# Modulation rows of the MLA stages: multiplied on ScalarE, added on GpSimd

**Profiler page.** The page is one execution under the profiler, slowest core; times in us unless marked ns, Lnnn a source line. Parts: engine busy times, 40 slices in busy tenths (PEclk is TensorE's granted clock), DMA queues, the critical chain, the costliest instruction groups (busy, mean ns, idle before and its releaser), DMA issues.

```text
span 3006.8 us, 49670 instructions
## 1 busy us (share of the span) xinstructions
PE 2719.2 (90%) x20691; PEld 2600.9 (86%) x20691; DVE 1932.9 (64%) x2216; ACT 1258.5 (42%) x1431; POOL 1447.8 (48%) x1134
## 2 busy tenths in 40 slices
PE   3998789999985899999988999999779989789999
PEld 3998679999983899999985999999759989589998
DVE  6657867576558865766677665765776555684654
ACT  2444444444434444444455443444434433344443
POOL 0890849749577197494790098396380000000000
PEclk7999889999997899999988999999889989789999
DMA  7775548667663486676660487676535644134453
GB/s 276 255 255 170 187 144 276 234 206 256 220 207 118 142 267 234 211 256 219 218 218 1 161 266 245 205 263 224 173 132 178 203 147 141 56 113 140 142 182 124
DMA packets 357446, 576.23 MB, mean 192 GB/s; under 512 B 22271, under 2 KB 297914, under 8 KB 357178
## 3 DMA queue, kind: packets, MB, share of 16 engines
q1 hardware_dynamic: 357306, 574.29, 56.5%
HBM read 573.20 MB, written 1.05 MB: 191 GB/s over the span
## 4 chain that ended last, share of the span: by engine, by line
PE 66%; DVE 9%; POOL 6%; ACT 3%; issue 2%; DMA 1%; SPq 0%; POOLq 0%; DVEq 0%; ACTq 0%
PE ps L1795 55%; PE ps L1848 3%; POOL mod_acc L662 3%; POOL mod_w L657 2%; PE ps L1854 1%; DVE wlo L1110 1%; PE ps L2183 1%; ACT whi L700 1%; PE ps L1905 1%; DVE z L1263 1%; DMA raw<-in_diff_w_in_dram 1%; DVE z L1241 0%; PE ps L1998 0%; DVE z L1645 0%; DVE z L1524 0%
## 5 line engine op out<-in xcount | busy, mean ns | idle before, releaser
L1110 DVE TENSOR_TENSOR wlo<-raw,whi 128x2048 fp32r<-128x2048 f32 x387 | 969.5, 2508 | 627.9 <-ACT whi L700 626.7
L1795 PE MATMUL ps<-H_hi,whi 128*128 128x256 f32 x3840 | 1097.6, 286 | 41.3 <-issue 17.5
L1795 PE MATMUL ps<-H_lo,whi 128*128 128x256 f32 x3840 | 1092.5, 285 | 0.0
L1795 PE MATMUL ps<-H_hi,wlo 128*128 128x256 f32 x3840 | 1092.2, 284 | 0.0
L700 ACT ACTIVATE whi<-raw 128x2048 fp32r<-128x2048 f32 (+1 forms) x402 | 760.1, 1893 | 658.7 <-DMA raw<-in_ffn_w_in_dram 263.8
L662 POOL TENSOR_TENSOR mod_acc<-mod_acc,mod_w 128x512 f32<-128x512 f32 x450 | 802.6, 1811 | 0.0
L1795 PEld LDWEIGHTS ps<-H_hi,whi 128*128 128x128 f32 x3840 | 742.7, 193 | 48.2 <-issue 45.1
L1795 PEld LDWEIGHTS ps<-H_lo,whi 128*128 128x128 f32 x3840 | 742.8, 193 | 1.2 <-issue 1.0
L1795 PEld LDWEIGHTS ps<-H_hi,wlo 128*128 128x128 f32 x3840 | 742.5, 193 | 0.0
L1795 PE MATMUL ps<-A_hi,whi 128*128 (+1 forms) x1880 | 537.7, 286 | 21.2 <-DVE wlo L1110 21.2
L1795 PE MATMUL ps<-A_hi,wlo 128*128 (+1 forms) x1880 | 535.3, 285 | 0.0
(11 more groups left out here) (351 smaller groups left out, 2852.3 us busy)
## 6 DMA issues: line engine op xcount, KB each, us to landing
raw<-in_ffn_w_in_dram SPq DMA_DIRECT2D x176, 1024.0 KB, 5.5
mod_w<-in_w_mod_dram SPq DMA_DIRECT2D x180, 768.0 KB, 5.4
raw<-in_ffn_w_out_dram SPq DMA_DIRECT2D x88, 1024.0 KB, 4.9
raw<-in_w_gate_up_dram SPq DMA_DIRECT2D x22, 1024.0 KB, 5.1
raw<-in_ssm_w_in_dram SPq DMA_DIRECT2D x20, 1024.0 KB, 7.0
raw<-in_w_in_dram SPq DMA_DIRECT2D x14, 1024.0 KB, 5.0
raw<-in_diff_w_in_dram SPq DMA_DIRECT2D x12, 1024.0 KB, 7.6
raw<-in_w_down_dram SPq DMA_DIRECT2D x11, 1024.0 KB, 4.9
```

Of the source, the lines that this page charges most:

```text
L1110: tt(wlo[b % RAW][:, r], raw[b % RAW][:, r], whi[b % RAW][:, r].bitcast(F32), ALU.subtract).then_inc(w_lo, 1)
L1795: m = pe.matmul(out, l, r, start=first and i == 0, stop=last and i == 2, skip_group_check=rest)
```

**Old kernel.**

- time, median of 3 runs: 3006.1 us (3005.63 to 3016.19)
- span of the profiled execution: 3006.8 us (against the 3006.1 us median)
- busy: PE, PEld: 2719.2 us (90%), 2600.9 us (86%)
- busy: DVE, ACT, POOL: 1932.9 us (64%), 1258.5 us (42%), 1447.8 us (48%)
- chain that ended last: PE, DVE, POOL: 66%, 9%, 6%
- first MLA stage, second MLA stage: about 270 to 400 us, 2124 to 2252 us

**Reference program.**

```python
cond = jax.nn.silu(c)                                   # (1, 1024)
for i in range(DEPTH):                                  # DEPTH = 4
    mod = (cond @ w_mod[i] + b_mod[i]).reshape(-1, 3, 3, 1024)
    x = _sublayer(x, ffn_0, mod[:, 0], ...)
    x = _sublayer(x, (mla, diff, ssm, mla)[i], mod[:, 1], ...)
    x = _sublayer(x, ffn_1, mod[:, 2], ...)

def _sublayer(x, fn, mod_j, g, b, weight):
    shift, scale, gate = mod_j[:, 0, None, :], mod_j[:, 1, None, :], mod_j[:, 2, None, :]
    y = fn(x * (1 + scale) + shift)
    return _layernorm(DEEPNORM_ALPHA * x + weight * gate * y, g, b)

def _mla(h, ...):                                       # 8 heads
    cq, ckv, k_rope = split(h @ w_in)
    q, kv = rmsnorm(cq) @ w_q_up, rmsnorm(ckv) @ w_kv_up
    o = causal_softmax_attention(q, k, v)
    return o @ w_out
```

**Patch.** In the MLA stages ScalarE multiplies all sixteen half rows, at fixed places of its program: row 0 straight into `mod_acc`, the others in place. GpSimd only adds rows 1 to 7, and VectorE takes no part. The half rows are asked for earlier, one behind each weight block.

```diff
-MLA_DVE = 2
-        turns = [1, 1, 4, 4, 6, 7, 8, 9, 10, 11] + 6 * [12]
+        turns = [1, 1, 3, 3, 4, 5, 6, 7, 8, 9, 10, 11] + 4 * [12]
...
+        mod_scaled = [sem("mod_scaled0"), sem("mod_scaled1")]
...
 # gpsimd
+            def add_scaled(sub, k, half):
+
+                pool.wait_ge(mod_scaled[half], (DC - 1) * (sub // 9) + k)
+                pool.wait_ge(mod_used[half], DC * sub + k)
+                w, total = mod_w[:, half, :], mod_acc[:, half, :]
+                for i in range(0, MODU, PIECE):
+                    added = nc.gpsimd.tensor_tensor(total[:, i:i + PIECE], total[:, i:i + PIECE], w[:, i:i + PIECE], ALU.add)
+                added.then_inc(mod_used[half], 1)
...
-                for k in range(MLA_DVE if st.kind == "mla" else 0, DC):
+                for k in range(1 if st.kind == "mla" else 0, DC):
                     for half in range(2):
-                        modulate(sub, k, half)
+                        (add_scaled if st.kind == "mla" else modulate)(sub, k, half)
...
 # scalar
-            def attend(n, heads, scale, kind):
+            def attend(n, heads, scale, kind, between=lambda i: None):
...
                         turned(i - 2)
+                    between(i)
                     if i >= 4 and kind in ("mla", "xatt"):
                         rounded(i - 4)
...
+                sub = st.args[0] + 1
+
+                def scaled(u):
+                    k, half = u // 2, u % 2
+                    act.wait_ge(mod_loaded[half], 16 * (DC * (sub - 1) + k + 1))
+                    to, done = (mod_w, mod_scaled) if k else (mod_acc, mod_used)
+                    if k == 0:
+                        act.wait_ge(s["mod_sum"], sub)
+                    nc.scalar.activation(to[:, half, :], mod_w[:, half, :], ACT.Copy, scale=cond[:, k:k + 1]).then_inc(done[half], 1)
+
+                scaled(0)
+                scaled(1)
                 latent(0, 2)
                 convert(kv.b - 1)
                 latent_std(0, KVR)
                 latent(1, 2)
                 latent_hi(0, 0, 2)
+                scaled(2)
                 convert(kv.b)
                 latent(2, 1)
+                scaled(3)
                 convert(kv.b + 1)
                 keys(0)
                 latent_std(1, QR)
...
                 convert(q.b)
                 keys(1)
+                scaled(4)
                 values(1)
                 convert(q.b + 1)
+                scaled(5)
                 for j in range(q.n):
...
                     convert(q.b + j + 2)
-                attend(n, MLA_H, 192.0 ** -0.5, "mla")
+                    scaled(6 + j)
+                attend(n, MLA_H, 192.0 ** -0.5, "mla", lambda i: scaled(9 + i) if 1 <= i <= 6 else None)
                 projected(st)
...
 # vector
-            def modulate(sub, k, half):
...
-                    ts(mod_acc[:, half, :], w, cond[:, 0:1], None, ALU.mult).then_inc(mod_used[half], 1)
...
-                stt(mod_acc[:, half, :], w, cond[:, k:k + 1], mod_acc[:, half, :], ALU.mult, ALU.add).then_inc(mod_used[half], 1)
...
                 convert(kv.b - 1)
-                modulate(sub, 0, 0)
-                modulate(sub, 0, 1)
                 carry(st)
                 latent_n(0, 0, 2)
                 latent_lo(0, 0, 2)
                 convert(kv.b)
-                modulate(sub, 1, 0)
-                modulate(sub, 1, 1)
                 convert(kv.b + 1)
```

More of the change, by code:

```diff
@@ L1123, in convert_open @@
                 tt(wlo[b % RAW][:, r], raw[b % RAW][:, r], whi[b % RAW][:, r].bitcast(F32), ALU.subtract).then_inc((w_open, w_lo)[h], 1)
-            def modulate(sub, k, half):
[L1127 to L1130, removed]
-                    ts(mod_acc[:, half, :], w, cond[:, 0:1], None, ALU.mult).then_inc(mod_used[half], 1)
-                    return
-                dve.wait_ge(mod_used[half], DC * sub + k)
-                stt(mod_acc[:, half, :], w, cond[:, k:k + 1], mod_acc[:, half, :], ALU.mult, ALU.add).then_inc(mod_used[half], 1)
             def coefficients(sub, n):
@@ L1473, in dve_mla @@
                     nc.vector.memset(KRz[64 - 64 * i:128 - 64 * i, i, :], 0.0)
-                sub = st.args[0] + 1
                 convert(kv.b - 1)
-                modulate(sub, 0, 0)
-                modulate(sub, 0, 1)
                 carry(st)
```

**Estimate beforehand.** The modulation rows were taken to set the end of both MLA stages. About 21 us gained there, less 18 to 20 us given back through late weight blocks and rows, was to make 3002 us, range 2988 to 3015 us.

**Effect.** Slower: a run takes 0.83% more time than it did.

The kernel became slower: 3033.48 us (3032.74 to 3035.55) against 3005.86 us of the kernel before, measured beside it; the ratio is 1.0083, 95% interval 1.0062 to 1.0104. The forecast was 3002 us (2988 to 3015), no change beyond 0.5%.

The account below looks back on a forecast made before the run.

Parts of the forecast that it names:

- TensorE's wait at the end of both stages: End of both MLA stages: TensorE's idle time before the modulation rows' products, 7.43 and 5.93 us, would be freed.
- the overlapped residual: End of each MLA stage: VectorE would form the residual while TensorE still works, an estimated 4 us more per stage.
- the rows and the weight blocks would hold each other in the queue: Load queue, MLA stages: weight blocks wait behind half rows' additions, so the first exponential comes about 7 us later.
- the round of a buffer: Half-row buffers: 4.3 us to land, 1.45 to scale, 3.8 to add; 9.5 us for two units, about 4.8 each.
- the multiplications would cost attention about 3 us: Attention, each MLA stage: first exponential about 7 us later, last about 10 us later, as ScalarE runs in order.
- Given back per stage: Both MLA stages: late weight blocks and rows delay the last exponential about 10 us each, 18 to 20 us in all.
- Gained at the end: End of both MLA stages: 13.4 us of idle TensorE plus 4 us per stage from the residual, about 21 us.
- The rival that was named: Attention: six rows at 5.9 us a unit hold each head; 17 us late per stage, about 3022 us; slower side 0.13.

**Why the prediction was wrong.**

The main cause of the loss is that the load queue, which issues in order, now has a modulation row that waits for an addition ahead of each weight block. The conversions that ScalarE makes for the q projection and the first output blocks came late, and the first exponential of attention came 14.7 us later in the first MLA stage and 13.3 us in the second. When only the places of these loads were changed, and VectorE and GpSimd multiplied as before, it already came 9.0 us later in the first stage. With row 3 in a buffer of its own, so that those blocks stood behind no addition, the kernel took 3014.73 us, and the loss went from 0.83% to 0.20%. The second cause is the multiplications between the heads: with these back on GpSimd and nothing else changed it took 3024.79 us, and with both undone 3001.44 us, 0.33% (0.23 to 0.42) faster than before the change.

- **That TensorE's wait at the end of both stages would vanish: right.** 7.43 and 5.93 us of idle time went to none, and VectorE formed the residual while TensorE worked. From the start of the projection to the next stage the kernel gained 9.6 and 7.1 us; the forecast was about 10.7 us each, as the overlapped residual was put at 4 us and gave 2.0 and 1.0 us. GpSimd's earlier end, though, bought little of it. Its last addition ended at 389.38 us, but ScalarE rounded the sum only at 407.46, behind the conversion of the next stage's weights (a wait of 6.74 us for them). When only the places of asking were changed, the wait also vanished, since TensorE came 10.6 us later, and the next stage still began only 1.6 us later: the first 7 us of delay were free in the kernel before.
- **That the rows and the weight blocks would hold each other in the queue: right as a mechanism, half the size.** The forecast had the first exponential 7 us later; it was 14.7 and 13.3 us. The term that was mis-sized is the round of a buffer. It was counted as one half row landing, being scaled and being added, 4.3 + 1.45 + 3.8 = 9.5 us for two half rows. The measured rounds were 13.1 and 14.9 us. In program order ScalarE scales the row only after it has converted the weight block asked for behind it, so the round runs through that block: 0.4 us to ask for the row, 3.0 us to issue six loads, 3.2 us to land, 1.1 us to convert, 1.6 us to scale, 3.8 us to add make the 13.1 us. The two rounds were together 9.0 us longer than counted, and the first exponential missed its forecast by 7.7 us.
- **That the multiplications would cost attention about 3 us: too small.** Attention was 6.8 us longer in the first stage and 5.7 us in the second. In the first stage ScalarE waited 2.4 us (1.08 + 1.30 us) for rows that came late. The multiplication (1.56 us; 1.45 was estimated) stands ahead of the copy of the head's output, and VectorE waited 9.5 us instead of 3.7 us for these copies. With six of the sixteen multiplications, those between the heads, back on GpSimd the wait was 3.7 us again and attention took 26.4 us instead of 31.6, so 5.2 of the 6.8 us go with them; 1.6 us remain.
- **The sum.** Given back per stage: 20.5 and 17.9 us by the start of the projection, where 10 us were forecast. Gained at the end: 9.6 and 7.1 us. The difference, 10.9 + 10.8 = 21.7 us, is the measured loss in the two stages. The forecast's own terms (21 us gained, 18 to 20 us given back) make 3003 to 3005 us rather than 3002. The rival that was named (rows holding each head, 3022 us; by 21 us gained and twice 17 us given back it would be 3019) had the right sign, but put the loss into attention, where only a third of it arose.

What stays open: 2.1 us of the difference lie outside the two MLA stages, most of it (2.9 us) between them, in stages that the change leaves alone, and 0.8 us come back after the second. The kernel in which only the places of the loads were changed lost 0.22%, but in its profiled execution only 2.8 of 10.4 us arose in the MLA stages; the cause of the rest is not known.

With the weights in time and the heads free, the first exponential still stays 4.2 us late, counted from the start of the stage (347.74 us against 342.34, in a stage that began 1.2 us later). The trace puts this on VectorE and not on the multiplications that ScalarE does before it: from its first rotation product to this exponential VectorE did the same operations in 20.4 us (from 327.37 us), with 0.33 us of idle time, where it had taken 14.3 us (from 328.07 us) before the change. Operations that became longer ran beside GpSimd's additions, which stood back to back from 326.19 to 347.68 us; that moving the additions gives the time back was not tried. A wait that was not removed is ScalarE's for the next stage's weights ahead of the rounding of the sum.

**What to carry to other kernels.**

A load queue that issues in order passes every wait on to all loads behind it: before moving a load that waits for a buffer, look for the urgent load that will stand behind it, and follow the loop until it closes, through the engine that serves both in its own program order. ScalarE was busy only 42% of the time, yet it had no room for extra work at a point where the chain passes through it: a multiplication of 1.56 us put ahead of a copy that VectorE waits for made each head longer by about that much. Where TensorE idles at the end of a stage, a delay before it is free up to about that idle time, and not much further: with 7.43 us of idle time, 9.0 of 10.6 us were taken up with the loads alone moved, and 9.6 of 20.5 us after the change.

**What the runs showed of the hardware that was not expected.**

Issuing costs the queue more than one looks for: the six loads of a q block took 3.00 to 3.45 us of the queue, half a microsecond each, before the next load could be asked for, while a half row alone took 0.34 us. An addition of GpSimd grew to more than twice its length beside VectorE's splits of weights. In the kernel with row 3 in a buffer of its own and the heads free of multiplications (timelines of GpSimd and VectorE, first stage):

```profile
378.67 2.03 POOL L665 TENSOR_SCALAR mod_w<-mod_w,cond 128x512 f32<-128x512 f32 x3
380.66 7.90 POOL L670 TENSOR_TENSOR mod_acc<-mod_acc,mod_w 128x512 f32<-128x512 f32 x3
...
381.21 6.19 DVE L1154 TENSOR_TENSOR wlo<-raw,whi 128x2048 fp32r<-128x2048 f32 x2 [1.38 <-ACT whi L717]
```

Three additions took 7.90 us instead of 3.7 to 3.8 us, and two splits 6.19 us instead of the 4.50 us that they took after the change, when GpSimd had already ended. The SBUF — State Buffer page of the Trainium skill says (Who interferes with whom) that a VectorE instruction with two inputs in SBUF contends with a GpSimd instruction that reads SBUF; this trace agrees, as both were slower at once.

Which of the two gets slower differed with what GpSimd did. The product of the rotation on VectorE (two inputs in SBUF), first in the kernel before, beside a multiplication and then beside an addition, and below in the kernel with row 3 in a buffer of its own and the heads free:

```profile
331.05 6.82 POOL L657 TENSOR_SCALAR mod_w<-mod_w,cond 128x512 f32<-128x512 f32 x3
333.15 0.41 DVE L1468 TENSOR_TENSOR rtmp<-QRp,cosm 128x256 f32<-128x256 f32 x1
337.84 4.27 POOL L662 TENSOR_TENSOR mod_acc<-mod_acc,mod_w 128x512 f32<-128x512 f32 x3
338.29 1.30 DVE L1468 TENSOR_TENSOR rtmp<-QRp,cosm 128x256 f32<-128x256 f32 x1
```

```profile
337.54 10.14 POOL L679 TENSOR_TENSOR mod_acc<-mod_acc,mod_w 128x512 f32<-128x512 f32 x6
339.64 1.49 DVE L1501 TENSOR_TENSOR rtmp<-QRp,cosm 128x256 f32<-128x256 f32 x1
```

Beside GpSimd's multiplication the product kept its 0.41 us, while the multiplication, which also ran beside two splits of weights, took 6.82 us instead of about 2.0; beside an addition the product took 1.30 to 1.51 us. The stretch before the first exponential, where the change put more of the additions, is where these longer products stand.
